# A recurrent layer on one core: tanh and exponential move behind ScalarE's next chunk roundings, and the input gate's product behind VectorE's bank evacuation

## The chip, the core and the metric

One core of a Trainium2 chip runs the whole program in one launch. TensorE multiplies, ScalarE evaluates functions and rounds, VectorE combines tiles and empties PSUM banks, SyncE issues the weight transfers. The metric is device time in microseconds (us); lower is better. Every engine takes its own instructions strictly in the order written, and waits at an instruction until the semaphores that it names have reached their values.

## What is computed

The program runs a two-layer block (a gated linear recurrence, then attention with forget gates) and two more hybrid layers on 512 tokens of width 1024, all in fp32. The change touches the recurrence alone:

```
u = h @ w_in
xb, gate = u[..., :LRU_WIDTH], u[..., LRU_WIDTH:]
xc = causal_depthwise_conv(xb, conv_w, conv_b)
r = sigmoid(block_diag_linear(xc, wa, ba))
i = sigmoid(block_diag_linear(xc, wx, bx))
log_a = -LRU_C * r * softplus(-a_param)
a = exp(log_a)
mult = sqrt(-expm1(2.0 * log_a))
bterm = mult * (i * xc)
hs = associative_scan(a1*a2, a2*b1 + b2)   # hs[t] = a[t] * hs[t-1] + bterm[t]
y = hs * silu(gate)
return y @ w_out
```

LRU_WIDTH is 1536: twelve blocks of 128 channels.

## The kernel before

Each fp32 product is made of three fp32r matmuls: operands are split into a rounded part (`_hi`) and the remainder (`_lo`). Weights stream in as some 390 chunks of two 128x512 tiles (512 KB) through a ring of four buffers. For every chunk ScalarE rounds `w_hi` (L1030), VectorE subtracts `w_lo` (L1423), and TensorE multiplies. Chunks are prepared three to five ahead of the one in use. A chunk for the gates is only half filled, so its rounding is 128x512.

The program is one list of steps, `schedule()`, which every engine walks in the same order, each emitting its own part of a step. `turn` counts products; a product writes four PSUM banks, and successive turns alternate between banks 0 to 3 and 4 to 7. A turn may begin to write a bank when VectorE (or, for the gates, ScalarE) has emptied it of the turn two earlier. An "open and close" pair splits a product of eight contraction tiles in two: the opening half multiplies and prepares chunks, then come other steps of VectorE and ScalarE, then the closing half multiplies and empties the banks.

In the recurrent layer the twelve blocks are handled in three groups `b` of four, and each group in two halves. Half n (0 to 5; the text calls it stage n) runs so:

- `gates` n: TensorE multiplies the convolved block; ScalarE takes four sigmoids out of the banks into `g_r` and `g_i` (L1168).
- `exps` n on ScalarE (L1181): two Tanh into `g_t`, a table load, two Exp into `g_d`, 128x512 each, all from `g_r`.
- `input_gate` n, between the opening and the closing half of the product that follows. VectorE makes `g_r` (L1621, waits for the exps) and then the argument of the root in `g_t` (L1625, waits for L1621), ScalarE takes the root (L1186), VectorE meanwhile subtracts one chunk's `w_lo` and multiplies `g_i` with the convolved block `xc` (L1629).
- the closing half: VectorE empties four banks (L1462 for `x` and the gate branch, L1661 for the residual). Every step begins with `join`, which waits until the work of all steps before it is done, so the first evacuation also waits for the root.
- `scan` n: after a `join` that waits for ScalarE's Silu of the gate branch, VectorE multiplies `g_i` with `g_t` (L1633) and runs two scans (L1637). Sigmoids of stage n+1 wait for these scans, since both use the same tiles.

The products go: `x` 0, `x` 1, gates 0, `lru_gate` 0, gates 1, `x` 2, gates 2, `lru_gate` 1, gates 3, `lru_gate` 2, gates 4, residual j=0 (its opening half from group 0, its closing half from group 1), gates 5, residual j=1, then the two halves of the residual from group 2. `gate_mul` b multiplies the scan's result with the gate and splits it into `y_hi` (L1057) and `y_lo` (L1467), which the residual products wait for. Group 2's second pair of tiles (`at=2`) comes last, after scan 5.

Of the kernel before, what the change touches and what calls it, by code (L numbers as in the profile page):

```python
# [68 lines left out]
RING = 4  # L69
# [61 lines left out]
class Bind:  # L131
# [11 lines left out]
    "taps": {"act_out": 4},  # L143
    "conv": {"vec": 12, **SPLIT},
    "gates": {},
    "input_gate": {"act_out": 1, "vec": 3},
    "scan": {"vec": 3},
    "lru_gate": {"act_out": 4},
    "gate_mul": {"vec": 4, **SPLIT},
    "residual": {},  # L150
# [28 lines left out]
def schedule():  # L179
# [21 lines left out]
    def norm(gain):  # L201
        return [s("norm", gain=gain, part=0), s("norm", gain=gain, part=1)]

    def open_and_close(kind, *between, chunks=4, stats=False, **args):

        n = chunks // 2
        opening = s(kind, n, 0, part="open", **args)
        opening.incs = {}
        return [opening, *between, s(kind, n, 1, stats, part="close", **args)]

    def last_product(chunks, k, gain, **args):
# [6 lines left out]
    def gates(n):  # L218

        at = {"b": n // 2, "half": n % 2}  # L220
        now = {"exps": n} if n == 1 else {}
        return (s("gates", 1, 1, **at, **now), s("input_gate", ahead=True, **at), s("scan", **at))

    g = [gates(n) for n in range(6)]
    lru = [s("prep"), *norm(V_NG),
           *open_and_close("x", s("rates"), stats=True, b=0), s("taps", b=0),
           *open_and_close("x", s("conv", b=0), b=1), s("taps", b=1), g[0][0], s("conv", b=1, beside=True, exps=0),
           *open_and_close("lru_gate", g[0][1], b=0), g[0][2], g[1][0],
           *open_and_close("x", g[1][1], b=2), s("taps", b=2), g[1][2], g[2][0], s("conv", b=2, beside=True, exps=2),
           *open_and_close("lru_gate", g[2][1], b=1), g[2][2], g[3][0], s("gate_mul", b=0, beside=True, exps=3),  # L230
           *open_and_close("lru_gate", g[3][1], b=2), g[3][2], g[4][0], s("gate_mul", b=1, beside=True, exps=4),
           *open_and_close("residual", g[4][1], k="lru", b=0, j=0), g[4][2], g[5][0],
           s("gate_mul", b=2, at=0, beside=True, exps=5),
           *open_and_close("residual", g[5][1], g[5][2], s("gate_mul", b=2, at=2), k="lru", b=0, j=1),
           *last_product(2, "lru", V_NG + DT, b=2)]
    for n, step in enumerate(lru):
        if step.args.get("beside") or step.args.get("ahead"):
# [110 lines left out]
def build(nc, stream, xT, vecs, consts, positions, outT):  # L348
# [10 lines left out]
    with ctx:  # L359
# [633 lines left out]
        def split_slots(T, step):  # L993

            for n in range(AHEAD + bool(step.args.get("led")), AHEAD + step.chunks):
                yield n, (T.fixed["chunk"] + n) % RING

        def runs_ahead(step):

            return step.args.get("beside") or step.args.get("ahead")  # L1000

        def next_slot(T):

            return AHEAD, (T.fixed["chunk"] + AHEAD) % RING
# [3 lines left out]
        def _(act):  # L1008
# [2 lines left out]

            part_before = [None]

            def split_ahead(step):
                opened = part_before[0] == "open"
                if step.chunks:
                    part_before[0] = step.args.get("part")
                for n, slot in [next_slot(T)] if runs_ahead(step) else split_slots(T, step):


                    if n == RING - 1 and not opened:
                        wait(act, bank_ready, T.value("turn", 0, 4))
                    else:
                        act.wait_ge(chunk_used, T.value("used", n - RING + 1))
                    loaded = 16 * ((T.fixed["chunk"] + n) // RING + 1)
                    for _, var, per in T.loops:
                        loaded = var * (16 * per["chunk"] // RING) + loaded
                    act.wait_ge(raw_loaded[slot], loaded)
                    w = slice(0, used_columns(T, n))
                    A.activation(w_hi[:, slot, w], w_raw[:, slot, w], ACT.Copy).then_inc(hi_ready, 1)  # L1030
# [131 lines left out]
            def gates(step):  # L1162
                first = 4 * step.args["b"] + 2 * step.args["half"]
                set_ = 4 * (T.fixed["turn"] % 2)
                for q in range(2):
                    for n, (to, bias) in enumerate(((g_r, V_BA), (g_i, V_BX))):
                        banks(2 * q + n)
                        A.activation(halves(to[:, q, :]), in_order(bank[set_ + 2 * q + n][:, :]), ACT.Sigmoid,  # L1168
                                     bias=vec_t[:, bias + first + q:bias + first + q + 1]).then_inc(evacuated, 1)
                if "exps" in step.args:  # L1170
                    exps(step, 1)

            def exps(step, turns=0):

                first = 2 * step.args["exps"]
                if first == 0:
                    act.wait_ge(rates_v, RATES_V)
                act.wait_ge(evacuated, T.value("turn", 4 * turns, 4))
                for to, scale, func in ((g_t, rate, ACT.Tanh), (g_d, rate_m2, ACT.Exp)):
                    for q in range(2):  # L1180
                        A.activation(to[:, q, :], g_r[:, q, :], func, scale=scale[:, first + q:first + q + 1])\  # L1181
                            .then_inc(act_out, 1)
# [20 lines left out]
            def gate_mul(step):  # L1203
                b, at = step.args["b"], step.args.get("at", 0)
                split_vec(lambda n: gate_t(b, at + n), lambda n: 4 * b + at + n, lambda n: n + 1,
                          2 if "at" in step.args else 4)
                if "exps" in step.args:
                    exps(step)

            def q_hi_parts(step):  # L1210

# [187 lines left out]

            def emit(step):  # L1400
                split_ahead(step)
                if step.kind == "residual" and not step.args.get("apart"):
                    return
                if step.kind in kinds and step.args.get("part") != "open":
                    join(step)
                    if step.args["stats"]:
                        statistics(step)
                    kinds[step.kind](step)
# [5 lines left out]
        def _(dve):  # L1414
# [201 lines left out]

            def input_gate(step):
                blk = 4 * step.args["b"] + 2 * step.args["half"]
                acted(0)

                V.scalar_tensor_tensor(out=g_r, in0=g_d, scalar=1.0, in1=g_t, op0=ALU.add,  # L1621
                                       op1=ALU.mult).then_inc(vec, 1)

                got(1)
                V.scalar_tensor_tensor(out=g_t, in0=g_r, scalar=2.0, in1=g_r, op0=ALU.subtract,  # L1625
                                       op1=ALU.mult).then_inc(vec, 1)
                if step.args["ahead"]:
                    split_ahead(step)
                V.tensor_tensor(g_i, g_i, xc[:, blk:blk + 2, :], ALU.mult).then_inc(vec, 1)  # L1629

            def scan(step):
                blk = 4 * step.args["b"] + 2 * step.args["half"]
                V.tensor_tensor(g_i, g_i, g_t, ALU.mult).then_inc(vec, 1)  # L1633
                got(1)
                for q in range(2):

                    V.tensor_tensor_scan(xc[:, blk + q, :], g_d[:, q, :], g_i[:, q, :], 0.0,  # L1637
                                         ALU.mult, ALU.add).then_inc(vec, 1)
# [582 lines left out]
```

## Time and profile before

| | |
|---|---|
| median of 3 runs | 2157.07 us (2156.71 to 2157.43) |
| profiled execution, device time | 2156.69 us |
| its span, first to last instruction | 2154.8 us |
| TensorE busy | 2131.7 us (99%) |
| VectorE busy | 1291.5 us (60%) |
| ScalarE busy | 837.9 us (39%) |
| mean granted TensorE clock | 0.997 of full |
| recurrent layer in the span | about 20 to 218 us |

TensorE is busy 99% of the span, so what can be lost or won are its few gaps and the time in which its clock is lower. "Busy" for VectorE and ScalarE is an average over the whole program; in the recurrent layer both are far busier (VectorE 43.61 of the 50 us from 100 to 150, ScalarE 38.01). In timeline rows the first number is the start and the second the duration; where several instructions are merged (x4), the duration is from the first start to the last end, and two neighbours can overlap by about 0.1 us. A mark such as [1.61 <-DVE arena L1462] is the engine's idle time just before the row and what ended it. The start-to-start distance of TensorE's 128x512 matmuls is 0.22 us; the duration printed, 0.38 us, includes the pipeline.

### The profile page before, as it was taken

What the parts mean: (1) busy time and instruction counts of PE and PEld (TensorE: products, weight loads), DVE (VectorE), ACT (ScalarE), POOL (GpSimd) and SP (SyncE); (2) the same over time, 40 slices, a digit from 0 to 9 for tenths busy, and PEclk for the clock granted to TensorE, in tenths of its full rate; (3) what the DMA queues carried; (4) which work ended last, traced back from release to release, by engine and by line L of the source; (5) the groups of instructions that cost most, each with busy time, mean ns of one, the idle gap of its engine ahead of it and who ended that gap; (6) DMA issues with size and microseconds to landing.
All of it is one profiled execution on the core that took longest, in us unless ns stands there. A gap on an engine that the chain in (4) does not pass through costs nothing.

```text
span 2154.8 us, 27916 instructions
## 1 busy us (share of the span) xinstructions
PE 2131.7 (99%) x10212; PEld 1850.7 (86%) x10222; DVE 1291.5 (60%) x1848; ACT 837.9 (39%) x1174; POOL 1.4 (0%) x6
## 2 busy tenths in 40 slices
PE   9999999999999999999999999999999999999998
PEld 8878878878888888888888888888888888888887
DVE  8888785768665645656454455765435655553545
ACT  6776464645443313224222223443312234222222
POOL 0000000000000000000000000000000000000000
PEclk9999999999999999999999999999999999999999
DMA  5323212222232233232333323222333233333332
GB/s 181 116 100 108 88 60 79 79 84 98 79 101 86 98 101 104 97 108 88 108 103 103 103 93 108 89 79 90 106 99 106 87 110 106 98 98 107 99 106 79
DMA packets 59512, 211.68 MB, mean 98 GB/s; under 512 B 6736, under 2 KB 7120, under 8 KB 59280
## 3 DMA queue, kind: packets, MB, share of 16 engines
q1 hardware_dynamic: 59040, 208.83, 29.6%
q8 instruction: 70, 1.15, 0.2%
q0 software_dynamic: 224, 1.31, 0.2%
q14 instruction: 34, 0.28, 0.0%
q10 hardware_dynamic: 144, 0.12, 0.0%
HBM read 208.14 MB, written 2.10 MB: 98 GB/s over the span
## 4 chain that ended last, share of the span: by engine, by line
PE 83%; DVE 3%; ACT 1%; issue 1%; DVEq 0%; ACTq 0%
PE bank L690 24%; PE bank L691 24%; PE bank L692 24%; PE bank L685 2%; PE bank L686 2%; PE bank L687 2%; PE bank L870 1%; PE bank L862 1%; ACT arena L1255 0%; PE bank L940 0%; PE bank L938 0%; PE bank L939 0%; DVE w_lo L1423 0%; PE bank L843 0%; PE bank L950 0%
## 5 line engine op out<-in xcount | busy, mean ns | idle before, releaser
L1423 DVE TENSOR_TENSOR w_lo<-w_raw,w_hi 128x1024 fp32r<-128x1024 f32 x387 | 463.8, 1214 | 681.2 <-ACT w_hi L1030 680.1
L1030 ACT ACTIVATE w_hi<-w_raw 128x1024 fp32r<-128x1024 f32 x387 | 400.0, 1046 | 836.6 <-PE bank L692 805.9
L690 PE MATMUL bank<-h_hi,w_hi 128*128 128x512 f32 x1788 | 681.3, 381 | 2.3 <-DVE arena L1462 1.1
L691 PE MATMUL bank<-h_lo,w_hi 128*128 128x512 f32 x1788 | 677.7, 379 | 0.0
L692 PE MATMUL bank<-h_hi,w_lo 128*128 128x512 f32 x1788 | 677.7, 379 | 0.0
L690 PE MATMUL bank<-y_hi,w_hi 128*128 128x512 f32 x1048 | 398.9, 381 | 5.4 <-DVE y_lo L1467 3.4
L691 PE MATMUL bank<-y_lo,w_hi 128*128 128x512 f32 x1048 | 397.7, 380 | 0.0
L692 PE MATMUL bank<-y_hi,w_lo 128*128 128x512 f32 x1048 | 397.7, 379 | 0.0
L690 PEld LDWEIGHTS bank<-h_hi,w_hi 128*128 128x128 f32 x1788 | 337.9, 189 | 53.3 <-issue 3.9
L691 PEld LDWEIGHTS bank<-h_lo,w_hi 128*128 128x128 f32 x1788 | 338.0, 189 | 48.7 <-issue 1.4
L692 PEld LDWEIGHTS bank<-h_hi,w_lo 128*128 128x128 f32 x1788 | 337.9, 189 | 48.0
L690 PEld LDWEIGHTS bank<-y_hi,w_hi 128*128 128x128 f32 x1048 | 198.5, 189 | 35.0 <-DVE w_lo L1423 4.5
L691 PEld LDWEIGHTS bank<-y_lo,w_hi 128*128 128x128 f32 x1048 | 198.5, 189 | 28.3 <-issue 0.2
L692 PEld LDWEIGHTS bank<-y_hi,w_lo 128*128 128x128 f32 x1048 | 198.4, 189 | 28.3
L1057 ACT ACTIVATE y_hi<-arena 128x512 fp32r<-128x512 f32 (+1 forms) x144 | 86.6, 630 | 184.8 <-DVE arena L2054 90.0
L1462 DVE TENSOR_TENSOR arena<-bank,rms 128x512 f32<-128x512 f32 (+1 forms) x168 | 107.5, 688 | 34.6 <-PE bank L692 33.5
L1467 DVE TENSOR_TENSOR y_lo<-arena,y_hi 128x512 fp32r<-128x512 f32 x128 | 79.7, 684 | 0.2 <-ACT y_hi L1057 0.2
L1661 DVE TENSOR_TENSOR x<-bank,x 128x512 f32<-128x512 f32 x104 | 66.6, 687 | 19.6 <-PE bank L692 19.4
L685 PE MATMUL bank<-w_hi,h_hi 128*128 128x512 f32 x192 | 73.0, 380 | 1.7 <-DVE w_lo L1423 1.7
L686 PE MATMUL bank<-w_lo,h_hi 128*128 128x512 f32 x192 | 72.8, 379 | 0.0
L687 PE MATMUL bank<-w_hi,h_lo 128*128 128x512 f32 x192 | 72.8, 379 | 0.0
L685 PEld LDWEIGHTS bank<-w_hi,h_hi 128*128 128x128 f32 x192 | 36.3, 189 | 7.4 <-DVE w_lo L1423 2.1
(241 smaller groups left out, 1518.6 us busy)
## 6 DMA issues: line engine op xcount, KB each, us to landing
w_raw<-in_stream SPq DMA_DIRECT2D x389, 512.0 KB, 3.3
x<-in_x_t SPq DMA_DIRECT2D x8, 256.0 KB, 6.6
out_t<-x SPq DMA_DIRECT2D x8, 256.0 KB, 2.2
arena<-in_consts POOLq DMA_DIRECT2D x1, 1024.0 KB, 5.5
w_raw<-in_stream SPq DMA_DIRECT2D x2, 256.0 KB, 4.2
arena<-in_positions POOLq DMA_DIRECT2D x1, 256.0 KB, 6.1
vec_t<-in_vecs ACTq DMA_DIRECT2D x1, 112.5 KB, 3.1
ident<-in_consts SPq DMA_DIRECT2D x1, 64.0 KB, 6.5
```

The lines of the kernel that those rows point to most:

```text
L685: pe.matmul(out, a_h[:, t], w_h, start=first, stop=False)
L686: pe.matmul(out, a_h[:, t], w_l, start=False, stop=False)
L687: mm = pe.matmul(out, a_l[:, t], w_h, start=False, stop=last)
L690: pe.matmul(out, w_hi[:, slot, w], streamed(a_h), start=first, stop=False)
L691: pe.matmul(out, w_hi[:, slot, w], streamed(a_l), start=False, stop=False)
L692: mm = pe.matmul(out, w_lo[:, slot, w], streamed(a_h), start=False, stop=last)
L1030: A.activation(w_hi[:, slot, w], w_raw[:, slot, w], ACT.Copy).then_inc(hi_ready, 1)
L1057: A.activation(y_hi[:, slot, :], src, ACT.Copy).then_inc(a_hi, 1)
L1423: V.tensor_tensor(w_lo[:, slot, w], w_raw[:, slot, w], w_hi[:, slot, w].bitcast(F32), ALU.subtract).then_inc(lo_ready, 1)
L1462: V.tensor_tensor(halves(tile(n)), product_bank(n), halves(rms[:, :]), ALU.mult).then_inc(evacuated, 1)
L1467: V.tensor_tensor(y_lo[:, slot(n), :], tile(n), y_hi[:, slot(n), :].bitcast(F32), ALU.subtract).then_inc(a_lo, 1)
L1661: V.tensor_tensor(x_n, product_bank(n), x_n, ALU.add).then_inc(evacuated, 1)
```

## The change

Tanh and exponential of stages 1, 3, 4 and 5 are emitted by the opening half of the product that follows, after that step's chunk roundings. In stages 3, 4 and 5 the opening half also rounds one chunk more, the one that `input_gate` rounded until now, and VectorE subtracts that chunk's `w_lo` at the start of `input_gate` ("first") where it did so between L1625 and L1629 ("between"). Stages 0 and 2 keep their exps inside `conv`. In all stages the product of `g_i` with `xc` moves from the end of `input_gate` to the start of `scan`, behind the closing half's evacuation, and the next product waits for it (`got(1)`).

```
@@ schedule
-    "input_gate": {"act_out": 1, "vec": 3},
-    "scan": {"vec": 3},
+    "input_gate": {"act_out": 1, "vec": 2},
+    "scan": {"vec": 4},
...
+        if exps is not None:
+            opening.args["exps"] = exps
+            opening.incs = {"act_out": 4}
...
-        now = {"exps": n} if n == 1 else {}
-        return (s("gates", 1, 1, **at, **now), s("input_gate", ahead=True, **at), s("scan", **at))
+        return s("gates", 1, 1, **at), s("input_gate", ahead="first" if n > 2 else "between", **at), s("scan", **at)
...
-           *open_and_close("x", g[1][1], b=2), s("taps", b=2), g[1][2], g[2][0], s("conv", b=2, beside=True, exps=2),
-           *open_and_close("lru_gate", g[2][1], b=1), g[2][2], g[3][0], s("gate_mul", b=0, beside=True, exps=3),
-           *open_and_close("lru_gate", g[3][1], b=2), g[3][2], g[4][0], s("gate_mul", b=1, beside=True, exps=4),
-           *open_and_close("residual", g[4][1], k="lru", b=0, j=0), g[4][2], g[5][0],
-           s("gate_mul", b=2, at=0, beside=True, exps=5),
-           *open_and_close("residual", g[5][1], g[5][2], s("gate_mul", b=2, at=2), k="lru", b=0, j=1),
+           *open_and_close("x", g[1][1], exps=1, b=2), s("taps", b=2), g[1][2], g[2][0], s("conv", b=2, beside=True, exps=2),
+           *open_and_close("lru_gate", g[2][1], b=1), g[2][2], g[3][0], s("gate_mul", b=0, beside=True),
+           *open_and_close("lru_gate", g[3][1], exps=3, b=2), g[3][2], g[4][0], s("gate_mul", b=1, beside=True),
+           *open_and_close("residual", g[4][1], exps=4, k="lru", b=0, j=0), g[4][2], g[5][0],
+           s("gate_mul", b=2, at=0, beside=True),
+           *open_and_close("residual", g[5][1], g[5][2], s("gate_mul", b=2, at=2), exps=5, k="lru", b=0, j=1),
@@ ScalarE
+            def slots_of(step):
+
+                if runs_ahead(step):
+                    return [] if step.args.get("ahead") == "first" else [next_slot(T)]
+                slots = list(split_slots(T, step))
+                if step.args.get("exps", 0) > 2:
+                    n = AHEAD + step.chunks
+                    slots.append((n, (T.fixed["chunk"] + n) % RING))
+                return slots
...
             def emit(step):
                 split_ahead(step)
+                if "exps" in step.args and step.args.get("part") == "open":
+                    exps(step)
@@ VectorE
             def input_gate(step):
                 blk = 4 * step.args["b"] + 2 * step.args["half"]
+                if step.args["ahead"] == "first":
+                    split_ahead(step)
                 acted(0)
...
-                if step.args["ahead"]:
+                if step.args["ahead"] == "between":
                     split_ahead(step)
-                V.tensor_tensor(g_i, g_i, xc[:, blk:blk + 2, :], ALU.mult).then_inc(vec, 1)
 
             def scan(step):
                 blk = 4 * step.args["b"] + 2 * step.args["half"]
+                V.tensor_tensor(g_i, g_i, xc[:, blk:blk + 2, :], ALU.mult).then_inc(vec, 1)
+                got(1)
                 V.tensor_tensor(g_i, g_i, g_t, ALU.mult).then_inc(vec, 1)
-                got(1)
+                got(2)
```

`emit` on VectorE is not changed: it still calls `join(step)` ahead of `input_gate`, and `join` waits for `act_out`, which now counts the four exps of the opening half.

ScalarE, stage 1, from the sigmoids of gates 1 to the load of the root's table (`arena` with `bank` is a sigmoid, with `rate` Tanh, with `rate_m` Exp). Before:

```order
L1168 ACTIVATE arena<-bank,vec_t 128x512 x4
L1181 ACTIVATE arena<-arena,rate 128x512 x2
L1181 ACT_TABLE_LOAD
L1181 ACTIVATE arena<-arena,rate_m 128x512 x2
L1030 ACTIVATE w_hi<-w_raw 128x1024
L1030 ACTIVATE w_hi<-w_raw 128x512
L1030 ACTIVATE w_hi<-w_raw 128x1024
L1186 ACT_TABLE_LOAD
```

After:

```order
L1180 ACTIVATE arena<-bank,vec_t 128x512 x4
L1042 ACTIVATE w_hi<-w_raw 128x1024
L1042 ACTIVATE w_hi<-w_raw 128x512
L1191 ACTIVATE arena<-arena,rate 128x512 x2
L1191 ACT_TABLE_LOAD
L1191 ACTIVATE arena<-arena,rate_m 128x512 x2
L1042 ACTIVATE w_hi<-w_raw 128x1024
L1196 ACT_TABLE_LOAD
```

Two of three roundings have moved ahead of Tanh.

ScalarE, stage 3 (stage 4 has the same rows), from the rounding of the gate branch's product to the root. Before:

```order
L1057 ACTIVATE y_hi<-arena 128x512 x4
L1181 ACTIVATE arena<-arena,rate 128x512 x2
L1181 ACT_TABLE_LOAD
L1181 ACTIVATE arena<-arena,rate_m 128x512 x2
L1030 ACTIVATE w_hi<-w_raw 128x512
L1030 ACTIVATE w_hi<-w_raw 128x1024
L1186 ACT_TABLE_LOAD
L1186 ACTIVATE arena<-arena 128x1024
```

After:

```order
L1069 ACTIVATE y_hi<-arena 128x512 x4
L1042 ACTIVATE w_hi<-w_raw 128x512
L1042 ACTIVATE w_hi<-w_raw 128x1024
L1191 ACTIVATE arena<-arena,rate 128x512 x2
L1191 ACT_TABLE_LOAD
L1191 ACTIVATE arena<-arena,rate_m 128x512 x2
L1196 ACT_TABLE_LOAD
L1196 ACTIVATE arena<-arena 128x1024
```

Both roundings have moved ahead of Tanh; the number of table loads is the same.

VectorE, stage 3, from the remainder of the gate branch's product to the scans (`arena` with `bank` and `rms` is the evacuation). Before:

```order
L1467 TENSOR_TENSOR y_lo<-arena,y_hi 128x512 x4
L1423 TENSOR_TENSOR w_lo<-w_raw,w_hi 128x512
L1621 SCALAR_TENSOR_TENSOR arena<-arena 128x1024
L1625 SCALAR_TENSOR_TENSOR arena<-arena 128x1024
L1423 TENSOR_TENSOR w_lo<-w_raw,w_hi 128x1024
L1629 TENSOR_TENSOR arena<-arena 128x1024
L1462 TENSOR_TENSOR arena<-bank,rms 128x512 x4
L1423 TENSOR_TENSOR w_lo<-w_raw,w_hi 128x1024
L1633 TENSOR_TENSOR arena<-arena 128x1024
L1637 SCALAR_TENSOR_TENSOR arena<-arena 128x512 x2
```

After:

```order
L1477 TENSOR_TENSOR y_lo<-arena,y_hi 128x512 x4
L1433 TENSOR_TENSOR w_lo<-w_raw,w_hi 128x512
L1433 TENSOR_TENSOR w_lo<-w_raw,w_hi 128x1024
L1633 SCALAR_TENSOR_TENSOR arena<-arena 128x1024
L1637 SCALAR_TENSOR_TENSOR arena<-arena 128x1024
L1472 TENSOR_TENSOR arena<-bank,rms 128x512 x4
L1433 TENSOR_TENSOR w_lo<-w_raw,w_hi 128x1024
L1644 TENSOR_TENSOR arena<-arena 128x1024
L1646 TENSOR_TENSOR arena<-arena 128x1024
L1650 SCALAR_TENSOR_TENSOR arena<-arena 128x512 x2
```

The second `w_lo` stands ahead of the two gate operations (and behind the wait for the exps), the product with `xc` (now L1644) behind the evacuation.

## Rows read from the trace of the kernel before

**Rows 1.** Who TensorE waited for, whole span (total us, times, longest us)

```profile
PE bank L690 <- DVE y_lo L1467: 3.4, 1, 3.4
PE bank L690 <- DVE arena L1462: 2.7, 2, 1.6
```

**Rows 2.** Timeline of TensorE, 120 to 205 (start, duration, instruction, idle before)

```profile
123.22 0.46 PE L690 MATMUL bank<-h_hi,w_hi 128*128 128x512 f32 x1 [1.10 <-DVE arena L1462]
...
148.38 0.45 PE L690 MATMUL bank<-y_hi,w_hi 128*128 128x512 f32 x1 [1.61 <-DVE arena L1462]
...
158.60 0.38 PE L692 MATMUL bank<-y_hi,w_lo 128*128 128x512 f32 x1
162.38 0.77 PE L690 MATMUL bank<-y_hi,w_hi 128*128 128x512 f32 x1 [3.40 <-DVE y_lo L1467]
162.94 0.63 PE L691 MATMUL bank<-y_lo,w_hi 128*128 128x512 f32 x1
163.36 0.63 PE L692 MATMUL bank<-y_hi,w_lo 128*128 128x512 f32 x1
...
174.37 0.38 PE L776 MATMUL bank<-y_hi,w_hi 128*128 128x512 f32 x1
...
202.64 0.38 PE L692 MATMUL bank<-y_hi,w_lo 128*128 128x512 f32 x1
202.86 0.42 PE L690 MATMUL bank<-y_hi,w_hi 128*128 128x512 f32 x1
```

**Rows 3.** Timeline of VectorE, stages 2 to 3, 122 to 148

```profile
122.38 2.48 DVE L1462 TENSOR_TENSOR arena<-bank,rms 128x512 f32<-128x512 f32 x4 [0.47 <-PE bank L778]
...
126.89 1.23 DVE L1633 TENSOR_TENSOR arena<-arena 128x1024 f32<-128x1024 f32 x1 [0.89 <-ACT arena L1191]
...
141.71 0.69 DVE L1423 TENSOR_TENSOR w_lo<-w_raw,w_hi 128x512 fp32r<-128x512 f32 x1 [2.82 <-ACT w_hi L1030]
142.31 1.22 DVE L1621 SCALAR_TENSOR_TENSOR arena<-arena 128x1024 f32<-128x1024 f32 x1
143.57 1.22 DVE L1625 SCALAR_TENSOR_TENSOR arena<-arena 128x1024 f32<-128x1024 f32 x1
144.71 1.22 DVE L1423 TENSOR_TENSOR w_lo<-w_raw,w_hi 128x1024 fp32r<-128x1024 f32 x1
145.85 1.22 DVE L1629 TENSOR_TENSOR arena<-arena 128x1024 f32<-128x1024 f32 x1
147.54 2.48 DVE L1462 TENSOR_TENSOR arena<-bank,rms 128x512 f32<-128x512 f32 x4 [0.48 <-ACT arena L1186]
```

**Rows 4.** Timeline of ScalarE, stage 3, 137 to 148

```profile
137.18 1.33 ACT L1181 ACTIVATE arena<-arena,rate 128x512 f32<-128x512 f32 x2
...
139.82 1.33 ACT L1181 ACTIVATE arena<-arena,rate_m 128x512 f32<-128x512 f32 x2
141.06 1.56 ACT L1030 ACTIVATE w_hi<-w_raw 128x512 fp32r<-128x512 f32 x2
144.89 1.28 ACT L1186 ACT_TABLE_LOAD   x1 [2.27 <-DVE arena L1625]
146.19 1.06 ACT L1186 ACTIVATE arena<-arena 128x1024 f32<-128x1024 f32 x1
```

**Rows 5.** Timeline of ScalarE, then of VectorE, stage 1, 84 to 92

```profile
84.53 1.33 ACT L1181 ACTIVATE arena<-arena,rate 128x512 f32<-128x512 f32 x2
...
88.41 2.51 ACT L1030 ACTIVATE w_hi<-w_raw 128x1024 fp32r<-128x1024 f32 x3
...
91.23 1.22 DVE L1621 SCALAR_TENSOR_TENSOR arena<-arena 128x1024 f32<-128x1024 f32 x1
```

**Rows 6.** Timeline of ScalarE, then of VectorE, stage 5, 185 to 203

```profile
185.56 1.34 ACT L1181 ACTIVATE arena<-arena,rate 128x512 f32<-128x512 f32 x2
...
191.66 1.22 DVE L1621 SCALAR_TENSOR_TENSOR arena<-arena 128x1024 f32<-128x1024 f32 x1
...
201.99 1.29 DVE L1467 TENSOR_TENSOR y_lo<-arena,y_hi 128x512 fp32r<-128x512 f32 x2 [0.18 <-ACT y_hi L1057]
```

More of the change, by code:

```diff
@@ L202, in norm, with open_and_close @@
         return [s("norm", gain=gain, part=0), s("norm", gain=gain, part=1)]
-    def open_and_close(kind, *between, chunks=4, stats=False, **args):
+    def open_and_close(kind, *between, chunks=4, stats=False, exps=None, **args):
         n = chunks // 2
@@ L1017, in split_ahead @@
                     part_before[0] = step.args.get("part")
-                for n, slot in [next_slot(T)] if runs_ahead(step) else split_slots(T, step):
+                for n, slot in slots_of(step):
                     if n == RING - 1 and not opened:
@@ L1169, in gates, with exps @@
                                      bias=vec_t[:, bias + first + q:bias + first + q + 1]).then_inc(evacuated, 1)
-                if "exps" in step.args:
-                    exps(step, 1)
-            def exps(step, turns=0):
+            def exps(step):
                 first = 2 * step.args["exps"]
@@ L1177, in exps @@
                     act.wait_ge(rates_v, RATES_V)
-                act.wait_ge(evacuated, T.value("turn", 4 * turns, 4))
+                act.wait_ge(evacuated, T.value("turn", 0, 4))
                 for to, scale, func in ((g_t, rate, ACT.Tanh), (g_d, rate_m2, ACT.Exp)):
@@ L1206, in gate_mul @@
                           2 if "at" in step.args else 4)
-                if "exps" in step.args:
-                    exps(step)
             def q_hi_parts(step):
```

## The prediction

> **What bounds the kernel now.** The table says that TensorE is busy 99% of the span, so I read only its gaps. The view of TensorE's waits shows the two kinds that the change can reach: two waits for an evacuation (L1462), 2.7 us in all, and one for `y_lo` (L1467), 3.4 us [rows 1]. TensorE's timeline places them [rows 2]. At 123.22 the opening half of `lru_gate` 2 waits 1.10 for the bank that VectorE empties of `lru_gate` 1; at 148.38 residual j=0 waits 1.61 for the bank of `lru_gate` 2; at 162.38 its closing half waits 3.40 for the split of `gate_mul` 1. Behind this last wait the matmuls start 0.42 apart (162.94, 163.36) and not 0.22 apart (202.64, 202.86): half rate, the lower of TensorE's two clock levels. The closing half takes 174.37 - 162.38 = 11.99 us, the opening half, with as many matmuls, 158.60 + 0.22 - 148.38 = 10.44; the low clock costs 1.55.
>
> What do these waits hang on? From the evacuation at 122.38 to the one at 147.54, 25.16 us, I followed VectorE and ScalarE backwards [rows 3, 4]. The evacuation at 147.54 comes 0.29 after the end of the root (146.19 + 1.06 = 147.25), because `join` waits for it. The root's table load starts 0.1 after L1625 ends. L1621 follows the half chunk's `w_lo` (141.71), that follows its rounding (141.06), and that the exps, which start at 137.18 directly behind `y_hi`. Ahead of this lie sigmoids, scans and the product L1633, which waits for Silu (idle 0.89 at 126.89), and Silu waits for the evacuation at 122.38. There is no slack in this ring. TensorE's share of a stage is some 23.5 us (10.44 twice and a gates turn of twelve matmuls at 0.22), so the ring of ScalarE and VectorE, not their occupancy, sets the three waits. The two halves of the change are priced on this ring.
>
> **The product with `xc` moves onto the ring.** Before, L1629 runs at 145.85 to 147.07, while ScalarE loads the table and takes the root [rows 3, 4]. VectorE is still idle 0.48 behind it. Taking it away there therefore gains nothing: the root is late next, and the evacuation starts where it did. In its new place it stands behind the `join` for Silu and ahead of L1633, which waits for it, so its whole length lies on the ring. The price is that of an operation of 1024 elements followed by one that waits for it: L1621 to L1625, 143.57 - 142.31 = 1.26 [rows 3]. The lower bound is 1.14, from one whose successor does not wait for it (144.71 to 145.85). I take 1.26, since `got(1)` is such a wait. What is queued behind it on VectorE are the scans, for which ScalarE's sigmoids of the next stage wait. Once in each of six scans.
>
> Here a rule of the Trainium skill can be weighed. The rows show 0.12 between a successor that waits and one that does not [rows 3]. The page "VectorE: DVE Perf Modes", section "The DRAIN you can't avoid", says that a semaphore between two such operations costs nothing extra. By that rule the sum below would be 0.6 smaller; I keep to the row.
>
> **Stage 1: exps behind two roundings.** Before, from Tanh to L1621 is 91.23 - 84.53 = 6.70: the exps, then a whole and a half chunk rounded and split [rows 5]. After, the two roundings come first: 1.56 for such a pair, of which 0.10 overlaps the next instruction, so 1.46 [rows 4]. Then the exps, 139.82 + 1.33 - 137.18 = 3.97 [rows 4]; VectorE's `w_lo` lie beside them. Then the handover of an ACTIVATE to VectorE behind a `join`, 0.29 as from root to evacuation [rows 3, 4]. Sum 5.72, a gain of 0.98. With scan 0's product that is 1.26 - 0.98 = +0.28 for the ring.
>
> **Stages 3 and 4: exps behind two roundings, and a `w_lo` in front of the gate.** Before, from Tanh to L1621 is 142.31 - 137.18 = 5.13 [rows 3, 4]. After: 1.46 of roundings, 3.97 of exps, 0.29, and then the moved `w_lo`. It does not lie beside the exps, because VectorE's `join` of `input_gate`, which waits for all four of them, stands ahead of it. It costs 1.14 (144.71 to 145.85) [rows 3]. Sum 6.86: +1.73 in each. What is gained further on is nothing, since the `w_lo` taken out from between L1625 and the evacuation was hidden by the root too. Of the moved rounding's waits, the one for TensorE having used the opening half's second chunk is over by then: that half ends about 10.4 after its start at 123.22, so near 134, before 137.18.
>
> **Stage 5.** Two whole chunks are rounded first. A third one makes 2.51 out of 1.56, so a whole one adds 0.95 and two make 1.90 [rows 4, 5]. Then 1.90 + 3.97 + 0.29 + 1.14 = 7.30 against 191.66 - 185.56 = 6.10 [rows 6]: +1.20.
>
> **The sum.** Stages 0 and 1 +0.28; the product in scans 1 to 5, 5 x 1.26 = 6.30; stages 3 and 4, 2 x 1.73 = 3.46; stage 5, 1.20. That makes 11.24 by the time group 2's last `y_lo` is split. Does all of it reach TensorE? The first of the two `y_lo` from 201.99 is done near 202.68 (half of the pair's 1.29 and its tail), and TensorE takes up the third tile of the last residual's first product at 202.86 with no gap [rows 2, 6]. It is just in time, so any delay of the ring that TensorE has not already waited out becomes a new gap there. The gaps should then be: 2.6 at the `lru_gate` 2 opening (1.10 + 0.28 + 1.26), 4.6 at residual j=0 (1.61 + 1.26 + 1.73), 4.7 before its closing half (3.40 + 1.26), and a new one of 5.4 (1.73 + 1.26 + 1.20 + 1.26) where there was none. Low clock behind the first three shortens only the next wait. Behind the new one nothing is left that waits, so it costs what rows 2 show after 3.40 of idle: 1.55. Total 12.8. Against the profiled execution, 2156.69, that is 2169.5; the median of the runs is 0.38 above it, so I forecast 2169.8 for the changed kernel's.
>
> Bounds: without the handover (four times 0.29), with 1.14 per product and no clock loss (after 1.61 of idle there was hardly any), 11.24 - 1.2 - 0.6 = 9.4, about 2166.5. With the clock loss twice as long, 14.3, about 2171.4.
>
> **The rivals.** (a) *The change does what its words say.* The chunk work is hidden, ScalarE's roundings in a wait and the `w_lo` beside the exps. Then Tanh to L1621 is 3.97 + 0.29 = 4.26 in stages 3 to 5, a gain of 0.87, 0.87 and 1.84, and the sum is 0.28 + 6.30 - 3.58 + 1.55 = 4.6: 2161.6. Against it: Tanh starts directly behind `y_hi` [rows 4], so ScalarE has no wait there, and the program's order puts `join` first. (b) *The product is hidden too*, in VectorE's 0.89 wait for Silu [rows 3]. Then stages 1 and 3 bring `y_lo` at 162.38 forward by 1.85, the gap falls from 3.40 to 1.55, where the rows show no clock loss: 3.4 gained, 2153.7, too little to tell from no change. Against it: the product's own `join` waits for Silu. (c) *Faster: the product, not the root, holds the banks.* If the first evacuation is released as soon as VectorE is through, as the mark on PE at 122.38 would allow, each comes 1.14 sooner, two before 162.38 make 2.28, and with the 1.85 of (b) that is over the 3.40 from which on the third wait is gone with its clock loss: 4.95 gained, 2152.1. Against it: at 147.54 the mark names the root, and 0.48 of idle stands behind the product.
>
> **How the numbers follow.** 0.2% (4.3 us) is about what a measurement of this kernel can tell from no change. Forecast, 2166.5 to 2171.4: 0.72. Something between it and (a), or (a) itself, 2161.4 to 2166.5: 0.14. (b) or another result within 0.2%: 0.06. (c): 0.04. More than 2171.4: 0.04. So slower 0.90, same 0.06, faster 0.04. The range 2161.4 to 2171.5 takes in the forecast and (a) and leaves 0.14 out.
>
> **What would show it.** In the changed kernel's trace VectorE should be idle about 2.7 between the gate's second operation and the evacuation in stages 3 and 4; the product with `xc` should start right after Silu ends, and the one with `g_t` 1.26 later; from Tanh to the gate's first operation should be some 6.9 in stages 3 and 4. TensorE's gaps should be the four above, the last in the third tile of the residual from group 2, and the matmuls behind it at half rate. The forecast fails if the evacuation starts well before the root ends, if the `w_lo` is split while the exps run, or if the last gap is missing.

## The result, and the profile after

The changed kernel takes 2168.56 us (median of five runs; 2167.40 to 2169.41) against 2157.07 before (five runs as well): a ratio of 1.0051, 95% interval 1.0041 to 1.0062. It is slower by some 11.5 us. The span of the profiled execution is 2166.7 against 2154.8.

TensorE is busy 99% of either span, so its occupancy tells nothing again; its waits do. The view of TensorE's waits of the changed kernel (total us, times, longest us) answers to [rows 1]:

```profile
PE bank L692 <- DVE arena L1472: 7.4, 2, 4.6
PE bank L692 <- DVE y_lo L1477: 7.3, 2, 5.1
...
PE bank L821 <- DVE h_lo L1577: 0.3, 1, 0.3
```

14.7 us in four waits where there were 6.1 in three. The third line is a wait in the next layer, behind all that the change touches; it had 1.8 us in four waits before. TensorE's timeline of the changed kernel answers to [rows 2]. Its first row is a matmul of the layer's first product that has its like in every kernel here (0.78 long; at 22.81 in the kernel before); times are counted from it when kernels are compared:

```profile
23.38 0.78 PE L692 MATMUL bank<-h_hi,w_hi 128*128 128x512 f32 x1
...
125.20 0.45 PE L692 MATMUL bank<-h_hi,w_hi 128*128 128x512 f32 x1 [2.83 <-DVE arena L1472]
...
153.35 0.76 PE L692 MATMUL bank<-y_hi,w_hi 128*128 128x512 f32 x1 [4.61 <-DVE arena L1472]
153.91 0.63 PE L693 MATMUL bank<-y_lo,w_hi 128*128 128x512 f32 x1
154.34 0.64 PE L694 MATMUL bank<-y_hi,w_lo 128*128 128x512 f32 x1
...
168.61 0.77 PE L692 MATMUL bank<-y_hi,w_hi 128*128 128x512 f32 x1 [2.22 <-DVE y_lo L1477]
...
214.44 0.77 PE L692 MATMUL bank<-y_hi,w_hi 128*128 128x512 f32 x1 [5.10 <-DVE y_lo L1477]
215.00 0.63 PE L693 MATMUL bank<-y_lo,w_hi 128*128 128x512 f32 x1
```

The last wait is the new one. Behind the last three waits the matmuls start 0.43 apart instead of 0.22 (153.91, 154.34). The granted clock there is 0.52 of full (153.35 to 158.50), the lower of the two levels. There are 11 such spacings behind the first of these waits, 7 behind the second and 12 behind the third, which lose 2.46, 1.61 and 2.67 us.

VectorE in stages 2 and 3 of the changed kernel, for [rows 3]:

```profile
124.36 2.49 DVE L1472 TENSOR_TENSOR arena<-bank,rms 128x512 f32<-128x512 f32 x4 [1.61 <-ACT arena L1196]
...
128.87 1.23 DVE L1644 TENSOR_TENSOR arena<-arena 128x1024 f32<-128x1024 f32 x1 [0.89 <-ACT arena L1201]
130.13 1.22 DVE L1646 TENSOR_TENSOR arena<-arena 128x1024 f32<-128x1024 f32 x1
131.38 2.34 DVE L1650 TENSOR_TENSOR_SCAN arena<-arena 128x512 f32<-128x512 f32 x2
...
142.03 0.69 DVE L1433 TENSOR_TENSOR w_lo<-w_raw,w_hi 128x512 fp32r<-128x512 f32 x1
146.15 1.23 DVE L1433 TENSOR_TENSOR w_lo<-w_raw,w_hi 128x1024 fp32r<-128x1024 f32 x1 [3.43 <-ACT arena L1191]
147.29 1.22 DVE L1633 SCALAR_TENSOR_TENSOR arena<-arena 128x1024 f32<-128x1024 f32 x1
148.55 1.23 DVE L1637 SCALAR_TENSOR_TENSOR arena<-arena 128x1024 f32<-128x1024 f32 x1
152.52 2.48 DVE L1472 TENSOR_TENSOR arena<-bank,rms 128x512 f32<-128x512 f32 x4 [2.75 <-ACT arena L1196]
```

Three things stand here. The product with `xc` (L1644) follows the same 0.89 wait for Silu as the next product did before, and L1646 comes 1.26 behind it. The moved `w_lo` at 146.15 stands behind a wait of 3.43 for the exps, and the gate behind that. And where the product and a `w_lo` stood ahead of the evacuation, VectorE is now idle 2.75 for the root.

ScalarE in stage 3, for [rows 4]:

```profile
140.41 1.58 ACT L1042 ACTIVATE w_hi<-w_raw 128x512 fp32r<-128x512 f32 x2
141.88 1.33 ACT L1191 ACTIVATE arena<-arena,rate 128x512 f32<-128x512 f32 x2
...
149.87 1.28 ACT L1196 ACT_TABLE_LOAD   x1 [4.02 <-DVE arena L1637]
151.16 1.06 ACT L1196 ACTIVATE arena<-arena 128x1024 f32<-128x1024 f32 x1
```

The two roundings precede Tanh, and ScalarE then waits 4.02 for VectorE's gate. In stage 1 (first two lines) and stage 5 it is the same, for [rows 5, 6]:

```profile
86.18 1.59 ACT L1042 ACTIVATE w_hi<-w_raw 128x1024 fp32r<-128x1024 f32 x2
91.94 1.23 DVE L1633 SCALAR_TENSOR_TENSOR arena<-arena 128x1024 f32<-128x1024 f32 x1 [2.82 <-ACT arena L1191]
...
194.71 2.02 ACT L1042 ACTIVATE w_hi<-w_raw 128x1024 fp32r<-128x1024 f32 x2
202.03 1.22 DVE L1633 SCALAR_TENSOR_TENSOR arena<-arena 128x1024 f32<-128x1024 f32 x1
...
213.61 1.29 DVE L1477 TENSOR_TENSOR y_lo<-arena,y_hi 128x512 fp32r<-128x512 f32 x2 [0.18 <-ACT y_hi L1069]
```

The last line is where the ring ends: 213.61 - 23.38 = 190.23 us after the common matmul, against 201.99 - 22.81 = 179.18 before. That is 11.05 us.

### The profile page after: what moved, and what is told of

Same layout as the page of the kernel before. It is cut to its first block, busy times and chain, and to the rows that moved or that the text cites. A ratio compares the mean times of both kernels' runs of the same rounds, so it can differ in the third digit from the quotient of the medians.

```text
span 2166.7 us, 27926 instructions
## 1 busy us (share of the span) xinstructions
PE 2136.2 (99%) x10222; PEld 1857.2 (86%) x10222; DVE 1292.3 (60%) x1848; ACT 837.7 (39%) x1174; POOL 1.4 (0%) x6
## 3 DMA queue, kind: packets, MB, share of 16 engines
q0 software_dynamic: 224, 1.31, 0.2%
## 4 chain that ended last, share of the span: by engine, by line
PE 83%; DVE 3%; ACT 1%; issue 1%; DVEq 0%; ACTq 0%
PE bank L692 24%; PE bank L694 24%; PE bank L693 24%; PE bank L687 2%; PE bank L688 2%; PE bank L689 2%; PE bank L872 1%; PE bank L864 1%; ACT arena L1263 0%; PE bank L941 0%; PE bank L942 0%; PE bank L940 0%; DVE w_lo L1433 0%; PE bank L845 0%; PE bank L952 0%
```

## The experiments

The theory is that a ring of VectorE and ScalarE paces this layer, and that each half of the change lengthens it. The rivals are those of the prediction. One table holds all kernels. The ring's end is the start of the last `y_lo` pair after the common matmul, and the last column, the stage, is the distance of the gate's first operations of stages 3 and 4; both are read from one profiled execution. The medians are of 5 to 11 runs, and ratios (with 95% interval) are to the kernel before in the same series of runs.

| kernel | median us | ratio | ring's end | median less ring's end | stage 3 |
|---|---|---|---|---|---|
| before | 2157.07 | | 179.18 | 1977.9 | 25.17 |
| changed | 2168.56 | 1.0051 (1.0041 to 1.0062) | 190.23 | 1978.3 | 28.16 |
| e1 product back | 2160.27 | 1.0013 (1.0004 to 1.0022) | 182.74 | 1977.5 | 26.92 |
| e2 product only | 2164.39 | 1.0034 (1.0021 to 1.0048) | 186.63 | 1977.8 | 26.42 |
| e3 `w_lo` beside exps | 2165.85 | 1.0037 (1.0023 to 1.0051) | 187.06 | 1978.8 | 27.04 |
| e4 root free, changed | 2166.19 | 1.0041 (1.0028 to 1.0055) | 187.92 | 1978.3 | 28.04 |
| e5 both waits off, before | 2152.30 | 0.9978 (0.9969 to 0.9987) | 174.93 | 1977.4 | 23.79 |
| e6 both waits off, changed | 2158.88 | 1.0008 (0.9999 to 1.0017) | 181.85 | 1977.0 | 25.47 |
| e7 Silu free, before | 2154.17 | 0.9986 (0.9977 to 0.9995) | 176.14 | 1978.0 | 24.18 |
| e8 root free, before | 2156.40 | 0.9997 (0.9988 to 1.0006) | 178.64 | 1977.8 | 25.03 |
| e9 product early | 2149.45 | 0.9962 (0.9948 to 0.9976) | 171.62 | 1977.8 | 22.48 |
| e10 gate first | 2147.04 | 0.9954 (0.9940 to 0.9967) | 169.53 | 1977.5 | 22.22 |
| e11 product in scan, waits off | 2157.38 | 1.0001 (0.9991 to 1.0010) | 179.67 | 1977.7 | 23.73 |

The fifth column is the main finding: over a spread of 21 us the time is the ring's end plus 1977.9, within 0.9 us, in all 13 kernels. By itself it says only that what comes behind the last `y_lo` takes the same time everywhere. That VectorE's and ScalarE's ring sets this end in the kernel before and in the changed one, and not TensorE, is what the gaps and the experiments below show.

**The two halves apart.** e1 puts the product back into the changed kernel; e2 moves it alone in the kernel before (the same edit the other way round):

```
...
                 if step.args["ahead"] == "between":
                     split_ahead(step)
+                V.tensor_tensor(g_i, g_i, xc[:, blk:blk + 2, :], ALU.mult).then_inc(vec, 1)
...
             def scan(step):
...
-                V.tensor_tensor(g_i, g_i, xc[:, blk:blk + 2, :], ALU.mult).then_inc(vec, 1)
-                got(1)
                 V.tensor_tensor(g_i, g_i, g_t, ALU.mult).then_inc(vec, 1)
-                got(2)
+                got(1)
```

> The changed kernel with only the product of g_i and xc put back to the end of input_gate. My theory: the product cost 1.26 us on the ring in every scan, so the ring keeps only the reordering: -0.98 in stage 1, +1.73 in stages 3 and 4, +1.20 in stage 5, 3.7 by the last y_lo of group 2, plus 0 to 2.6 of low clock behind the last gap. TensorE's gaps: near 0.1 at the lru_gate 2 opening, 3.3 at residual j=0, 3.4 before its closing half (less what the low clock takes), 2.9 in the last one. Time about 2161.8 (2160.5 to 2163.5). Rival (a), the reordering hides the chunk work: faster than the kernel before by about 3, so 2154. Rival (c), the product and not the root holds the banks: slower than the changed kernel, over 2168.6.

> The kernel before with only the product moved to the start of scan. My theory: 6 x 1.26 = 7.6 us by the last y_lo, plus a low clock behind the last gap of at most 2.6, less up to 1.9 of waits for h_lo further on: about 2165.6 (2164 to 2167). Gaps: 3.6 at the lru_gate 2 opening, 2.9 at residual j=0, up to 4.7 before its closing half, a new one of 2.5 in the residual of group 2. Rival (b), the product is hidden in the wait for Silu: 2157, no change. Rival (c): faster than before, 2152 to 2155.

The ring's end moves by +3.56 for the roundings (e1) and +7.45 for the product (e2), together 11.01, and 11.05 with both: the halves add up. A stage gets longer by 1.75 (e1) and 1.25 (e2) where 1.73 and 1.26 were forecast. In e1's VectorE timeline, stage 3, the product fills part of the time in which VectorE waits for the root anyway:

```profile
145.62 1.22 DVE L1641 TENSOR_TENSOR arena<-arena 128x1024 f32<-128x1024 f32 x1
148.45 2.48 DVE L1472 TENSOR_TENSOR arena<-bank,rms 128x512 f32<-128x512 f32 x4 [1.61 <-ACT arena L1196]
```

The idle time is 1.61 with the product there and 2.75 without: 1.14 is freed and nothing gained. That agrees with the forecast and speaks against rivals (b) and (c). e2's time lies within its range; e1's is 0.2 us below, and its last gap is 4.25 where 2.9 was expected: no low clock followed the third gap, as it does in the kernel before, so TensorE came to the last one sooner. In e2 a new wait of 1.29 for a `w_lo` (at 91.48) came up that I had not expected; it does not show in the ring's end (+7.45 for the 7.6 expected).

**The `w_lo` beside the exps.** e3 lets the opening half of stages 3 to 5 split the additional chunk itself, ahead of the wait for the exps:

```
+            def more(step):
+                if step.args.get("exps", 0) > 2:
+                    n = AHEAD + step.chunks
+                    return [(n, (T.fixed["chunk"] + n) % RING)]
+                return []
...
             def input_gate(step):
-                if step.args["ahead"] == "first":
-                    split_ahead(step)
```

> The changed kernel, but in stages 3, 4 and 5 VectorE subtracts the additional chunk's w_lo in the opening half, ahead of the wait for tanh and exponential, not behind it. My theory: the split then lies beside them and 1.14 leaves the ring in each of three stages, 3.4 in all: from Tanh to the gate's first operation 5.7 in place of 6.9 in stages 3 and 4, and a time of about 2165.1 (2164 to 2166.2). If the split was hidden already, or VectorE's order ahead of the gate does not matter: 2168.6, no change against the changed kernel.

```profile
141.69 1.82 DVE L1439 TENSOR_TENSOR w_lo<-w_raw,w_hi 128x512 fp32r<-128x512 f32 x2
145.81 1.23 DVE L1637 SCALAR_TENSOR_TENSOR arena<-arena 128x1024 f32<-128x1024 f32 x1 [2.30 <-ACT arena L1191]
```

In e3's VectorE timeline both `w_lo` (x2) now lie in the wait, and the gate follows the first rounding (140.07) by 5.74 instead of 6.88. The ring's end falls by 3.17, where 3.4 was expected (three stages at 1.14). So `join` ahead of the moved `w_lo` was worth 1.1 us in each of three stages.

**The root's wait alone.** In e4 the first evacuation behind an input gate does not wait for the root (one count less of `act_out`):

```
+                less = 4 if step.kind == "conv" else 0
+                if step.args.get("part") == "close" and root_pending[0]:
+                    less = 1
+                root_pending[0] = step.kind == "input_gate"
...
-                    wait(dve, s, T.value(name, -4 if step.kind == "conv" and name == "act_out" else 0))
+                    wait(dve, s, T.value(name, -less if name == "act_out" else 0))
```

> The changed kernel, but the first evacuation of a closing half behind an input gate no longer waits for ScalarE's root (which writes none of the tiles that it touches). My theory: the evacuation then starts up to 2.7 us sooner, the gaps at the lru_gate 2 opening and at residual j=0 shrink from 2.8 and 4.6 to about 1.2 and below 3.4, but Silu still comes behind the root on ScalarE, so the ring loses only some 0.1 a stage, the third gap grows by what the second lost, and the time stays: 2168.2 (2167 to 2169). Rival (c), an earlier evacuation closes the gaps for good: 4.9 less, about 2163.6.

A partial miss: 2166.19, between the theory's 2168.2 and rival (c)'s 2163.6. e4's VectorE timeline:

```profile
121.69 2.48 DVE L1479 TENSOR_TENSOR arena<-bank,rms 128x512 f32<-128x512 f32 x4
...
127.76 1.22 DVE L1651 TENSOR_TENSOR arena<-arena 128x1024 f32<-128x1024 f32 x1 [2.47 <-ACT arena L1201]
```

The evacuation comes with no idle time ahead of it, but the scan's product then waits 2.47 for Silu instead of 0.89: the stage shrinks by 0.12 only, as the theory said. What it overlooked is stage 4. There the residual's evacuation has no Silu behind it, and from gate to scan 9.56 us (174.24 to 183.80) stand against 11.27 (175.45 to 186.72): 1.71 us of the 2.31 by which the ring's end moves.

**Both waits, one, the other.** e7 and e8 drop one wait from the kernel before, e5 both; e6 drops both from the changed kernel. The scan's part:

```
+                if step.kind == "scan" and silu_pending[0]:
+                    less = 4
+                silu_pending[0] = step.kind == "lru_gate"
```

> Kernel before; only the scan's wait for the output gate's Silu is dropped. Theory: about 0.89 us less on the ring in each of the stages 0, 2 and 3, so that the first two gaps shrink by that and the third falls from 3.40 to about 0.7, with no low clock behind it: 2153.2 us (2152 to 2154.5). If the wait for Silu is hidden (the scan would wait for VectorE's own product or for ScalarE's root anyway): 2157, unchanged.

> Kernel before; only the first evacuation's wait for the root is dropped. Theory: the evacuation and the w_lo come before the root's end in every stage, but the scan then stands waiting for the same Silu, so that the ring's gain is small in the stages with a Silu and some 1.7 us in the stage that closes a residual: the first two gaps shrink, the third is about as long or longer: 2156.3 us (2155 to 2157.5). If the root's wait alone closes the ring: about 2150 to 2152.

> Kernel before; VectorE's first evacuation behind an input gate no longer waits for ScalarE's root, and the scan no longer for the output gate's Silu. Theory (the two engines close a ring through these two waits): the evacuation, the w_lo and the Silu wait leave it, about 4.4 us a stage, the ring falls to some 20.8 us a stage under TensorE's some 23.3, and TensorE's gaps of the kernel before (1.10, 1.61, 3.40 and the low clock behind the last) all go: 2149 us (2148 to 2151). If the two waits do not matter (TensorE's gaps come from something else): 2157.5, unchanged. If taking only one of the two matters, this run gives what that one gives alone.

> Changed kernel with the same two waits dropped. Theory: its ring of some 28 us a stage loses about 4.4, to some 23.6, near TensorE's own pace; the gaps are nearly gone (under 0.7 each): 2150.5 us (2149 to 2154), that is, nearly the whole difference between the two kernels goes, since the longer steps of ScalarE and VectorE are then covered by TensorE's work. If the change costs its time elsewhere than on this ring, the difference of 11 us against the kernel before with the same two waits dropped stays: about 2160 to 2168.

e7 and e8 came out as expected, though e7's third gap is 2.42 and not 0.7: the two gaps ahead of it shrank as well, so TensorE came there sooner, and a fourth gap of 1.28 (at 200.12) stands in the last residual. e5 and e6 missed: 1.3 and 4.9 us above the upper ends. e5's VectorE timeline shows why:

```profile
142.97 1.22 DVE L1638 TENSOR_TENSOR arena<-arena 128x1024 f32<-128x1024 f32 x1
144.28 2.48 DVE L1471 TENSOR_TENSOR arena<-bank,rms 128x512 f32<-128x512 f32 x4
146.68 1.21 DVE L1425 TENSOR_TENSOR w_lo<-w_raw,w_hi 128x1024 fp32r<-128x1024 f32 x1
147.81 1.22 DVE L1642 TENSOR_TENSOR arena<-arena 128x1024 f32<-128x1024 f32 x1
```

The evacuation and the `w_lo` no longer wait, but VectorE executes them in its order all the same, ahead of the scan's product. I had counted them as gone from the ring. What goes is VectorE's idle time, 0.48 and 0.89 [rows 3], 1.37 in all; the stage fell by 1.38. From the gate to the scan VectorE's own row of work is now the ring. In e6 the changed kernel's idle 2.75 and 0.89 go and 0.85 of a new wait comes, 2.79 less; its stage fell by 2.69. The new wait, in e6's VectorE timeline:

```profile
147.79 1.23 DVE L1435 TENSOR_TENSOR w_lo<-w_raw,w_hi 128x1024 fp32r<-128x1024 f32 x1 [0.85 <-ACT w_hi L1042]
```
Between e6 and e5 6.6 us are left (6.92 on the ring's end), so most of the change's price does not hang on these two waits, against e6's theory. The revised theory was that the roundings ahead of the exps stay (1.7 a stage), and that the product costs nothing where VectorE is busy from gate to scan either way. e11 below tests it.

**The product where no wait is left.** e9 takes e5 and puts the product into the opening half, ahead of its `w_lo`, where VectorE waits for the exps; e11 takes e5 and moves the product into the scan as the change does; e10 is e9 with the half chunk's `w_lo` of stages 3 to 5 behind the gate's two operations. e9's edit, beside the line taken out of `input_gate`:

```
+                if step.args.get("gated"):
+                    blk = 4 * step.args["gated"]["b"] + 2 * step.args["gated"]["half"]
+                    dve.wait_ge(evacuated, T.value("turn", 0, 4))
+                    V.tensor_tensor(g_i, g_i, xc[:, blk:blk + 2, :], ALU.mult).then_inc(vec, 1)
                 if step.chunks:
                     split_ahead(step, slice(0, -1 if closing else None))
```

e10's, beside a helper that subtracts one chunk:

```
+                gated = step.args.get("gated")
+                if gated and 2 * gated["b"] + gated["half"] > 2:
+                    put_off.extend((n - step.chunks, slot) for n, slot in split_slots(T, step))
-                if step.chunks:
+                elif step.chunks:
                     split_ahead(step, slice(0, -1 if closing else None))
```

> Kernel before with both waits dropped, and the product of g_i with xc taken from behind the gate's two operations to the opening half, ahead of its w_lo, where VectorE is idle 2.83 us in stages 3 and 4. Theory, as the run with both waits dropped left it (once the two waits are gone, the ring is VectorE's own row of work from the exps to y_lo, so what counts there is occupancy): the stage from gate to gate falls from 23.79 by 1.14 to some 22.65 us in stages 3 and 4, not in stage 2, where VectorE is not idle ahead of the gate. TensorE's one gap of 2.42 us falls to some 1.2: 2151.1 us (2150.3 to 2151.8). If the ring is still closed by a wait of ScalarE's: 2152.3, unchanged, and stages of 23.8.

> As the product early with both waits dropped, and in stages 3 to 5 the half chunk's w_lo stands behind the gate's two operations instead of ahead of them, so that the gate starts right behind the exps. Theory: 0.6 us for the w_lo and some 0.2 for the rounding that it waits for leave the stage: 21.8 us in stages 3 and 4, TensorE's gap of the kernel with both waits dropped falls to some 0.4: 2150.3 us (2149.5 to 2151.2). If the w_lo is then late for TensorE, a wait for w_lo L1426 appears and nothing is gained.

> Kernel before with both waits dropped, and the product of g_i with xc moved into the scan, as in the change. Theory (VectorE's occupancy is the ring then, and the product is in VectorE's row either way): from gate to scan nothing in stages 2 and 3 (9.6 us as with the product in its old place), 0.6 to 1.3 in stage 1 where VectorE waits for TensorE's bank, 1.26 in stage 5, which has no evacuation. TensorE's gap of 2.42 us grows to some 3.3: 2154 us (2152.8 to 2155.5), a price of some 1.7 against 7.3 us on the kernel with the waits. If the product costs its 1.26 in every scan wherever the ring is closed: some 2158 to 2160.

e11: from gate to scan 9.57 us in stages 2 and 3, 9.62 and 9.63 in e5, so the product's place costs nothing there (-0.05), as the revised theory said. In stages 1 and 5 it costs 1.26 and 1.25 (11.44 against 10.18, 7.67 against 6.42). I had missed stage 4, 2.36 us, and with it the time is 1.9 above the upper end. e11's VectorE timeline:

```profile
166.69 1.22 DVE L1425 TENSOR_TENSOR w_lo<-w_raw,w_hi 128x1024 fp32r<-128x1024 f32 x1
170.77 2.54 DVE L1671 TENSOR_TENSOR x<-bank,x 128x512 f32<-128x512 f32 x4 [2.86 <-PE bank L692]
```

There the evacuation waits for TensorE, which itself had waited 3.68 for `y_lo` and ran at half rate for 13 spacings (2.86 lost) behind that: with the two waits gone, TensorE's late matmuls are part of the ring in that stage. On the ring's end the product costs 4.73 us without the two waits (e11 against e5) and 7.45 with them (e2). That is most of the 6.92 between e6 and e5. The reordering's share is the other 2.19 (e6 against e11), less than its 3.56 with the waits: it still lengthens stage 3 by 1.74, but part of that is given back in stage 4, where e6 has less of the wait for TensorE (10.80 from gate to scan against 12.57). So the revised theory holds for stages 2 and 3 and not for the whole layer.

e9 and e10 came out faster than expected (2149.45 for 2150.3 to 2151.8, 2147.04 for 2149.5 to 2151.2). Timeline of VectorE in e9, stages 2 and 3:

```profile
114.98 1.22 DVE L2085 TENSOR_TENSOR arena<-arena 128x1024 f32<-128x1024 f32 x1
116.12 0.69 DVE L1428 TENSOR_TENSOR w_lo<-w_raw,w_hi 128x512 fp32r<-128x512 f32 x1
...
135.69 1.22 DVE L2085 TENSOR_TENSOR arena<-arena 128x1024 f32<-128x1024 f32 x1
138.60 0.69 DVE L1428 TENSOR_TENSOR w_lo<-w_raw,w_hi 128x512 fp32r<-128x512 f32 x1 [1.69 <-ACT w_hi L1033]
```

The product lies in the idle time (2.83 before, 1.69 now), and the stage is 1.31 shorter. I had read the gain from TensorE's gap alone and left out the low clock behind it (1.65 in e5, none in e9) and that stage 4 gains as well; the ring's end moved 3.31. In e10 the gate of stage 3 comes 0.87 sooner than in e9, close to the 0.85 priced. From there to the gate of stage 4 only 0.26 is gained, because the put-off `w_lo` now stands in VectorE's busy row ahead of the evacuation (8.92 from gate to scan, for 8.31). The rest, 0.96, comes by the gate of stage 5, which I had not priced: a whole `w_lo` and the rounding that it waits for leave the way to that gate. No evacuation follows there, and the `w_lo` hides in VectorE's wait for the root (1.54 in e9, 0.41 in e10). The ring's end falls by 2.09. e10 is the best version, 10.2 us below the kernel before and some 21.5 below the changed one.

## Why the prediction was right, and where not

- **The ring sets the time.** Right: the fifth column of the table, the gaps and e1 to e8. One link is weaker than the prediction has it, that Silu waits for the evacuation. When the evacuation is freed of the root (e8), Silu's table load starts right behind the rounding that follows the root on ScalarE (end 123.01, start 123.03), and the stage falls by 0.14 only.
- **The product, +1.26 in each of six scans.** Right: 1.25 a stage in e2. It rests on the place, though: in stages 2 and 3 of e11, where the two waits are gone, it costs nothing. The 1.26 against 1.14 is now seen on this same operation: L1644 to L1646 takes 130.13 - 128.87 = 1.26 with a waiting successor, e9's L2085 to its `w_lo` 116.12 - 114.98 = 1.14 without. The Trainium skill (page "VectorE: DVE Perf Modes", section "The DRAIN you can't avoid") tells of eight copies that took as long with a semaphore after each as with one at the end; here the wait costs 0.12, and the measurement decides. The difference of 1.26 and 1.14 makes 0.72 for six products, not the 0.6 that the prediction takes off; the forecast itself does not use it.
- **Stage 1, -0.98.** Right: from the first rounding to the gate 91.94 - 86.18 = 5.76, for 5.72.
- **Stages 3 and 4, +1.73 each.** Right: 147.29 - 140.41 = 6.88, for 6.86, and e3 shows that `join` was the reason for 1.14 of it. VectorE's idle 2.75 ahead of the evacuation was forecast as 2.7.
- **Stage 5, +1.20.** Right: 202.03 - 194.71 = 7.32, for 7.30.
- **The sum on the ring, 11.24.** Measured 11.05.
- **The gaps, 2.6, 4.6, 4.7 less low clock, 5.4.** Measured 2.83, 4.61, 2.22 and 5.10. The new one is in the place that was named.
- **The low clock behind the last gap, 1.55: the term that was mis-sized.** The step was that nothing behind it waits, so that it costs its full length. It was longer (2.67), and yet the time exceeds that of before by 11.5, only 0.4 more than the ring's end. Something behind did wait: the next layer's four waits for `h_lo` went from 1.8 us to 0.3. Behind these waits comes the first matmul of the next product, here in the kernel before and in the changed one:

```profile
226.92 0.78 PE L690 MATMUL bank<-h_hi,w_hi 128*128 128x512 f32 x1
...
239.28 0.78 PE L692 MATMUL bank<-h_hi,w_hi 128*128 128x512 f32 x1
```

It starts 24.93 us after the last `y_lo` pair before (from 201.99) and 25.67 in the changed kernel (from 213.61): 0.74 of the 2.67 is left, and the rest was taken up by then. Kernels with none of it behind the last `y_lo` (before, e3) and with 2.67 (changed) have the same fifth column within the scatter. Without the term the forecast would have been 2168.3.

Of the rivals, (a) asks for a `w_lo` beside the exps, which the changed order does not allow; where it is put there (e3), the roundings still cost their time. (b) is excluded by e2. (c) takes the evacuation for free of the root: in the changed kernel it waits 2.75 for it, and even e4, which does free it, stays slower than before. e8 frees it in the kernel before, and gains nothing clear of noise (2156.40 against 2156.86 in the same series) where (c) has 4.95.

## What to carry to other kernels

Where two engines hand work to and fro, price a moved instruction by what waits at its old place and at its new one: in the wait for a root it was free, at the start of the scan it cost its full length in each of six. A wait for "all work so far" (`join`) puts whatever is written behind it on the path; look for instructions that need less and place them ahead of it, as e3 and e9 do. And when a wait is dropped, count as gain only the idle time that it caused: the engine still executes what stood behind it.

## What the runs showed of the hardware

The length of an idle spell does not by itself decide whether TensorE's clock falls. After 2.83 us of idle the matmuls ran at full rate in the changed kernel (first row below, behind the one at 125.20 above; granted clock 1.00 from 125.20 to 130.20) and at half rate in e3 (the other rows; granted clock 0.52 from 124.85 to 131.20), for 14 spacings (3.06 us lost):

```profile
125.49 0.38 PE L693 MATMUL bank<-h_lo,w_hi 128*128 128x512 f32 x1
...
124.85 0.77 PE L692 MATMUL bank<-h_hi,w_hi 128*128 128x512 f32 x1 [2.83 <-DVE arena L1478]
125.41 0.63 PE L693 MATMUL bank<-h_lo,w_hi 128*128 128x512 f32 x1
125.83 0.63 PE L694 MATMUL bank<-h_hi,w_lo 128*128 128x512 f32 x1
```

Likewise 2.42 us ahead of the same matmul cost nothing in e7 (granted clock 1.00 from 159.75 to 164.00) and 1.65 us in e5 (0.57 from 158.14 to 162.00), where the rate fell only at the third matmul:

```profile
158.14 0.46 PE L690 MATMUL bank<-y_hi,w_hi 128*128 128x512 f32 x1 [2.42 <-DVE y_lo L1476]
158.43 0.39 PE L691 MATMUL bank<-y_lo,w_hi 128*128 128x512 f32 x1
158.65 0.60 PE L692 MATMUL bank<-y_hi,w_lo 128*128 128x512 f32 x1
159.04 0.63 PE L690 MATMUL bank<-y_hi,w_hi 128*128 128x512 f32 x1
```

What decides it was not found; a forecast should carry a few us of it as uncertain. In the changed kernel later waits took up most of it.
